# The sample's gates, output projection and norm2 in two halves of two tiles, the second beside the experts, and its queries in three passes

## The chip, the cores and the metric

One Trainium2 chip, one of its cores. The time is that of the whole launch on the device, in microseconds (us): a median over runs of the same kernel on the chip. The profile is one execution recorded by the hardware profiler.

## The reference, cut to what matters

Two layers work on two groups of tokens with shared weights: a context of 128 tokens ("prompt") and a sample of 512 tokens (four tiles of 128). All values are float32. Per layer and group:

```python
h = rms_norm(x, norm1) * (1 + sc1) + sh1
proj = h @ w_in                       # gates (3 x 1024), branch A, B, C inputs
ya, yb, yc = chunk_gating_mlp(...), hyena_branch(...), latent attention @ w_uv
ga, gb, gc = split(sigmoid(gates))
merged = ga * (ya @ w_branch_a) + gb * (yb @ w_branch_b) + gc * (yc @ w_branch_c)
x = x + g1 * (merged @ w_out)
h2 = rms_norm(x, norm2) * (1 + sc2) + sh2
q = h2 @ peer_wq                      # 8 heads x 2 halves x 128
# per head: top 16 of 128 keys twice, top 16 of the 256 sums -> 128 experts per token
a = gelu(einsum(peer_u[idx], h2)); y = einsum(g * a, peer_v[idx])
x = x + g2 * y
```

`w_in` is 1024 x 4448, `w_out` 1024 x 1024, `peer_wq` 1024 x 2048; `peer_u` and `peer_v` have 16384 rows of 1024 values, and every token picks its own 128 rows of each. A final norm ends both groups. The output projection and the gates are per token, so they can be computed for any two tiles of the sample apart from the others.

## The kernel before

The program consists of two streams that are woven into one instruction order per engine. The **expert stream** runs the retrieval: for tile t and expert e GpSimd gathers one row of `peer_u` and one of `peer_v` for each of 128 tokens (128 x 1024 values each, 0.52 MB) with an indirect DMA. For the prompt tile (`prompt_tile`) DVE forms the dot product (line 2074) and accumulates the v row, 18 slots later (`W_LAG`, lines 2114 and 2116). For the sample (`sample_tiles`) DVE forms the dot product and a diagonal matrix with the weight (line 2149), and TensorE accumulates `diag @ v_row` in two banks of PSUM (line 1318, two halves of 512 columns, 28 slots after the dot, `M_LAG`). u rows have a ring of 4 buffers, v rows 4 (prompt) or 6 (sample). After every 16 dots ScalarE takes the GELU of one head (line 1630). `select_part` picks the experts in five parts for each of four groups of two heads.

The **mixing stream** (`mix`, `queries`, `conditioning`, `last_norm`) does all else. Its order is the list `INSTS`: for each layer A (the conditioning, 24 weight chunks of 1 MiB), P (mixing of the prompt), its queries, S (mixing of the sample), and the queries of the sample in two passes: tile 0, then tiles 1, 2, 3. Each pass reads `peer_wq` anew in 8 chunks of 1 MiB. A turn is one bank of PSUM that TensorE fills and DVE or ScalarE takes; the turns of S rotate over seven banks, those of the queries over three.

In S a gate turn ("gate", b, t) yields 128 of the 1024 output columns of one gate for all 512 tokens: 8 products with a moving width of 512 (line 860, in `blocks_of`), and a branch turn 2, 2 or 4 products. ScalarE takes the sigmoid (line 1468), DVE multiplies and sums (lines 1862, 1866). There are 24 gate and 24 branch turns, then 8 turns of the output projection, after each of which DVE updates x (line 1873) and ScalarE squares it (line 1478), then norm2: a product with the averaging matrix (line 805), root, reciprocal (1690), eight scalings (1693) and eight shifts (1383). The first queries (line 867) need those. A float32 product is recorded as two passes.

Weights come by SP's queue into a ring of three slots of 1 MiB (`load`, line 685), in the order of `chunk_order`; a load waits until the chunk that held its slot has been used. The gates of S take 12 chunks of 1 MiB, the branches 4 times 0.5 and 4 times 0.5 MiB, the output projection 4 chunks of 1 MiB.

How the streams are woven stands in `cuts()`. Every expert step has a **slot**: the prompt stage of a layer has 174 (`PROMPT_SLOTS`; slots 0 to 19 are selection, dot e is at slot 20 + e), the sample stage 512 and some. S is laid on the prompt stage's slots by shares of a cost table (`cost`, `mix_share`): of its 2572 units 1228 stand before the first gate turn; the share is divided by 0.97 and multiplied by 174, and what comes out larger is put at slot 174. So the gates begin at slot 85 of the prompt stage. Behind slot 174 come the queries of tile 0 and then the sample stage: queries of tiles 1 to 3 at slots 17 to 156, the next layer's A at 157 to 252, P at 253 to 472, its queries at 473 to 508; in the last layer the final norms instead. Every engine follows this order, DVE and ScalarE with the mixing one slot later.

Of the kernel before, what the change touches and what calls it, by code (L numbers as in the profile page):

```python
# [92 lines left out]
QUERIES_S = [[Inst("Q", l, True, tiles) for tiles in ((0,), (1, 2, 3))] for l in range(LAYERS)]  # L93
# [3 lines left out]
                   for i in [ADAS[l], PROMPTS[l], QUERIES_P[l], SAMPLES[l]] + QUERIES_S[l]] + LASTS  # L97
# [15 lines left out]
def step_turns(m):  # L113
# [15 lines left out]
    return turns  # L129


def turn_order(i):
# [17 lines left out]
    if kind == "Q":  # L150
# [16 lines left out]
        return o  # L167
    s = kind == "S"
# [23 lines left out]
    for group in i.gate_groups():  # L192
        for b in range(3):
            for t in group:
                ring(("gate", b, t))
                if not s:
                    o.append((("gateb", b, t), None))
                ring(("branch", b, t))
    if not s:
        ring(("mt", 0), ("mt", 1))  # L200
    ring(*[("out", n) for n in range(4 * two)], "norm2")
# [3 lines left out]
RING = {"A": (0, 1, 2), "I": (0, 1, 2, 3, 4, 6, 7), "P": (0, 1, 2), "S": (0, 1, 2, 3, 4, 6, 7), "F": (0, 1, 2),  # L205
        "Q": (0, 1, 2)}


def turn_table():

    turns, places, used, at = {}, {}, [0] * 8, 0
    for i in INSTS:
        ring = 0
        for name, bank in turn_order(i):
# [4 lines left out]
            if bank == "ring":  # L219
                bank = RING[i.kind][ring % len(RING[i.kind])]  # L220
# [9 lines left out]
def bank_uses(last, bank):  # L230

    return max([n + 1 for (i, _), (b, n) in TURN.items() if b == bank and INSTS.index(i) <= INSTS.index(last)],
               default=0)


def chunk_order(i):
# [11 lines left out]
    if i.kind == "Q":  # L248
# [3 lines left out]
        return o  # L252
    take(("QK", 0), ("full", ("qk", i.NT - 1)))
# [13 lines left out]
    for n, group in enumerate(i.gate_groups()):  # L267
        last = group[-1]
        for b in range(3):
            if i.sample:  # L270
                take(("gate", b, n), ("full", ("gate", b, last)))
            else:
                take(("gate", b, n, 0), ("half", ("gate", b, n, 0)))
                take(("gate", b, n, 1), ("full", ("gate", b, last)))
            if b == 0:
                take(("ab", n), ("full", ("branch", 1, last)), 2)
        take(("c", n), ("full", ("branch", 2, last)))
    for n in range(D // CW):
# [2022 lines left out]
```

## Time and profile before

| | us |
|---|---|
| median of 3 runs | 4953.66 (4944.09 to 4954.17) |
| the profiled execution | 4948.02 |
| its span | 4946.0 |
| PE busy | 3994.3 (81%) |
| DVE busy | 3194.8 (65%) |
| GpSimd busy | 2500.0 (51%) |
| ScalarE busy | 599.3 (12%) |
| DMA moved | 1579.52 MB, 319 GB/s over the span |

The profile gives for each engine its busy time, and for a stretch also the TensorE clock that was granted (1 is full speed), the share of time in which the 16 DMA engines were busy and the rate at which they moved bytes. A wait is put down to what ended it. Lines are those of the kernel before. Layer 0's prompt stage comes first, its sample stage second, then both again for layer 1.

### The profile page before, as it was taken

The page shows a single profiled execution, that of the slowest core. Times are in us where ns is not written, and L with a number is a line of the kernel's source. Part 1 is how long each engine was busy: PE and PEld are TensorE (multiplying, and loading weights), DVE is VectorE, ACT ScalarE, POOL GpSimd, SP SyncE. Part 2 cuts the span into 40 slices and gives each one's busy share as a digit, 9 for nine tenths or more (in the row PEclk, how much of TensorE's full clock was granted, in tenths as well). Part 3 has the DMA queues.
Part 4 walks back from the last instruction along what each step waited for, and adds up shares of the span by engine and source line. Part 5 has one row for each costly group of instructions (what it writes and reads, how often), then busy time and mean ns, then how long its engine had stood idle before and what let it go on. Part 6 is the DMA issues. An engine that isn't in the chain of part 4 may idle for free.

```text
span 4946.0 us, 36846 instructions
## 1 busy us (share of the span) xinstructions
PE 3994.3 (81%) x10767; PEld 1782.0 (36%) x10767; DVE 3194.8 (65%) x7509; ACT 599.3 (12%) x1238; POOL 2500.0 (51%) x2570
## 2 busy tenths in 40 slices
PE   8889789767888886887778888987588777777777
PEld 4554343333333333443333433433233332322223
DVE  0256887647776556765655779774877876676763
ACT  1131330010000001010100314101000100000000
POOL 0002346415665555665555143551366677677774
PEclk9899899888999999999999989998799999999999
DMA  8545779848999999999999366994799999999997
GB/s 275 172 145 193 240 257 335 291 153 319 386 360 376 395 393 367 382 396 386 382 371 360 105 243 220 330 332 139 270 378 376 349 400 409 383 408 387 403 409 299
DMA packets 549494, 1579.52 MB, mean 319 GB/s; under 512 B 51168, under 2 KB 176688, under 8 KB 548018
## 3 DMA queue, kind: packets, MB, share of 16 engines
q0 software_dynamic: 368640, 1342.34, 71.7%
q1 hardware_dynamic: 180082, 234.68, 13.9%
q8 instruction: 90, 1.47, 0.1%
q14 instruction: 106, 0.87, 0.1%
q10 hardware_dynamic: 576, 0.16, 0.0%
HBM read 1574.21 MB, written 2.79 MB: 319 GB/s over the span
## 4 chain that ended last, share of the span: by engine, by line
DMA 34%; PE 22%; DVE 21%; POOL 12%; issue 7%; DVEq 2%; SPq 1%; ACT 1%; PEldq 0%; PEld 0%; ACTq 0%; POOLq 0%
DMA rows<-in_peer_u_dram,idx 30%; POOL rows L2182 10%; DVE rows L2074 8%; PE ps L1318 5%; PE ps L860 5%; PE ps L867 3%; DVE work L2116 3%; DMA rows<-in_peer_v_dram,idx 2%; PE ps L830 2%; POOL work L2182 2%; PE ps L900 1%; SPq L694 1%; DMA work<-in_peer_v_dram,idx 1%; DVEq L1951 1%; DVE work L1898 1%
## 5 line engine op out<-in xcount | busy, mean ns | idle before, releaser
L2182 POOL DMA_INDIRECT rows<-in_peer_u_dram,idx x1280 | 1250.4, 977 | 1526.8 <-DVE dots L2074 654.3
L2074 DVE CUSTOM_DVE_ANT_0 rows<-rows,ps 128x1024 f32<-128x1024 f32 x1024 | 1247.1, 1219 | 884.4 <-DMA rows<-in_peer_u_dram,idx 867.4
L1318 PE MATMUL ps<-rows,work 128*128 128x512 f32 x2736 | 1315.6, 614 | 283.9 <-DMA rows<-in_peer_v_dram,idx 256.5
L2182 POOL DMA_INDIRECT rows<-in_peer_v_dram,idx x940 | 928.0, 987 | 743.2 <-DVE work L2116 394.9
L1318 PEld LDWEIGHTS ps<-rows,work 128*128 128x128 f32 x2736 | 497.5, 194 | 1029.4 <-issue 814.8
L1318 PE MATMUL ps<-work 128*128 128x512 f32 x1360 | 659.2, 614 | 142.9 <-DMA work<-in_peer_v_dram,idx 127.2
L860 PE MATMUL ps<-h_s,ring 128*128 128x512 f32 x1024 | 473.0, 619 | 41.9 <-DVE work L1862 37.7
L1318 PEld LDWEIGHTS ps<-work 128*128 128x128 f32 x1360 | 246.0, 193 | 507.0 <-issue 391.8
L2074 DVE CUSTOM_DVE_ANT_0 rows<-rows,work 128x1024 f32<-128x1024 f32 x256 | 312.1, 1224 | 150.3 <-DMA rows<-in_peer_u_dram,idx 144.9
L2182 POOL DMA_INDIRECT work<-in_peer_v_dram,idx x340 | 320.8, 944 | 147.3 <-issue 87.5
L2149 DVE TENSOR_SCALAR work<-cst,acts,g_w 128x128 f32<-128x128 f32 x1024 | 366.9, 360 | 41.4 <-PE ps L1318 18.6
L2116 DVE SCALAR_TENSOR_TENSOR work<-rows,acts,work 128x1024 f32<-128x1024 f32 x254 | 325.5, 1282 | 15.7 <-DMA rows<-in_peer_v_dram,idx 11.0
L860 PEld LDWEIGHTS ps<-h_s,ring 128*128 128x128 f32 x1024 | 201.4, 199 | 307.5 <-issue 302.7
L860 PE MATMUL ps<-work,ring 128*128 128x512 f32 (+1 forms) x768 | 265.4, 498 | 38.6 <-DVE work L1866 30.4
L867 PE MATMUL ps<-ring,h_s 128*128 128x512 f32 x512 | 237.9, 611 | 21.4 <-ACT h_s L1383 21.4
L860 PEld LDWEIGHTS ps<-work,ring 128*128 128x128 f32 x768 | 128.8, 195 | 169.4 <-issue 123.6
L1630 ACT ACTIVATE acts<-dots 128x16 f32<-128x16 f32 x80 | 17.3, 216 | 1387.8 <-DVEq L2077 1387.7
L867 PE MATMUL ps<-ring,h_p 128*128 128x512 f32 x320 | 153.2, 628 | 23.8 <-DMA ring<-in_w_in_dram 18.0
L830 PE MATMUL ps<-ring,cond_t 128*2 128x256 f32 x768 | 169.8, 379 | 1.3 <-DVE work L1899 1.3
L867 PEld LDWEIGHTS ps<-ring,h_s 128*128 128x128 f32 x512 | 99.4, 197 | 143.2 <-issue 120.1
L1223 PE MATMUL ps<-turned,work 128*128 128x128 f32 x320 | 47.7, 297 | 88.6 <-ACT work L1502 74.2
L2074 DVE DVE_READ_ACCUMULATOR2_ANT dots<- 128x1 f32 x1280 | 105.3, 82 | 0.0
(292 smaller groups left out, 3213.4 us busy)
## 6 DMA issues: line engine op xcount, KB each, us to landing
ring<-in_w_in_dram SPq DMA_DIRECT2D x68, 1024.0 KB, 11.8
ring<-in_w_ada_dram SPq DMA_DIRECT2D x48, 1024.0 KB, 14.2
ring<-in_peer_wq_dram SPq DMA_DIRECT2D x48, 1024.0 KB, 5.2
rows<-in_peer_u_dram,idx POOLq DMA_INDIRECT x1280, 7.3
ring<-in_w_out_dram SPq DMA_DIRECT2D x16, 1024.0 KB, 13.3
rows<-in_peer_v_dram,idx POOLq DMA_INDIRECT x940, 7.3
ring<-in_tables_dram SPq DMA_DIRECT2D x10, 1024.0 KB, 8.0
ring<-in_w_in_dram SPq DMA_DIRECT2D x8, 832.0 KB, 9.3
```

The costliest lines, as they stand in the source:

```text
L694: sp.dma_start(dst, src).then_inc(params_in, 16)
L830: mm = pe.matmul(a[0:2, 0:CW], cond_t[:, 0:2, k], w[:, k, :], start=k == 0, stop=k == KC - 1)
L860: mm = pe.matmul(a[:, b * i.W:(b + 1) * i.W], w[:, at_w + k, c0 + b * P:c0 + (b + 1) * P], rhs[k], start=k == 0, stop=k == n_rhs - 1)
L867: mm = pe.matmul(a[:, :], lhs[4 * half + k], w[:, k, :], start=half + k == 0, stop=half * k == 3)
L900: mm = pe.matmul(a[:, 0:QK], v.h[:, k, j * P:(j + 1) * P], wqk[k // 4][:, k % 4, :], start=k == 0, stop=k == KC - 1)
L1318: mm = pe.matmul(y_acc[:, cols], diag[:, e % TOPK, :], v_row_of(t, e)[:, cols], start=e == 0, stop=e == EXPERTS - 1)
L1898: dve.match_replace(rep[k], value[:, 0:8], src[k], -3.0e38)
L1951: dve.drain()
L2074: dve.tensor_tensor_reduce(rows[:, s, :], rows[:, s, :], tok, 1.0, 0.0, ALU.mult, ALU.add, dots[:, e:e + 1]).then_inc(rows_u_free, 1)
L2116: ins = dve.scalar_tensor_tensor(y_p, v_row_of(t, e), acts[:, e:e + 1], y_p, ALU.mult, ALU.add)
L2149: dve.tensor_scalar(diag[:, e % TOPK, :], ident, acts[:, e:e + 1], g_w[:, t % 2, e:e + 1], ALU.mult, ALU.mult).then_inc(diag_ready, 1)
L2182: pool.indirect_dma_start(to, None, table, bass.IndirectOffsetOnAxis(ap=idx[:, t % 2, e:e + 1], axis=0)).then_inc(came, 16)
```

## The change

S ends now behind the attention. Its gates, output projection and norm2 become two pieces of a new kind G, one for tiles 0 and 1, one for tiles 2 and 3, each with a moving width of 256: a gate turn covers 256 output columns in two blocks of 8 products, so each piece has 12 gate turns, 12 branch turns, 4 turns of the output projection and norm2. Each piece loads all gate, branch and output weights (20 MiB). The first piece stays in the prompt stage: what stands before it is spread over a share of 0.77 (`S_SHARE`) of the slots, it takes the rest, so it starts at slot 138. The queries run in three passes: tile 0 behind the prompt stage as before, tile 1 at slots 17 to 58 of the sample stage, the second piece at 59 to 180 with three banks of PSUM and two gate buffers, tiles 2 and 3 at 181 to 240. `peer_wq` is read three times. The next layer's A moves to slots 241 to 316, P to 317 to 480, its queries to 481 to 508. The expert stream waits for the first piece's norm2 before tiles 0 and 1 and for the second's before tiles 2 and 3. Some buffers move, and the work area grows by 256 values per partition.

The diff, cut to its core:

```diff
+        if kind == "G":
+
+            self.W, self.NT, self.BPT = len(tiles) * P, len(tiles), 2
+        self.first = tiles[0] * P
...
-        return [(2 * n, 2 * n + 1) for n in range(4)] if self.sample else [(0,), (1,)]
+        return [(n,) for n in range(4 if self.sample else 2)]
+
+    def nth_norm(self, which):
+
+        return 0 if self.kind == "G" else which
...
-QUERIES_S = [[Inst("Q", l, True, tiles) for tiles in ((0,), (1, 2, 3))] for l in range(LAYERS)]
+HALVES = ((0, 1), (2, 3))
+GATES_S = [[Inst("G", l, True, tiles) for tiles in HALVES] for l in range(LAYERS)]
+QUERIES_S = [[Inst("Q", l, True, tiles) for tiles in ((0,), (1,), (2, 3))] for l in range(LAYERS)]
...
-                   for i in [ADAS[l], PROMPTS[l], QUERIES_P[l], SAMPLES[l]] + QUERIES_S[l]] + LASTS
+                   for i in (ADAS[l], PROMPTS[l], QUERIES_P[l], SAMPLES[l], GATES_S[l][0], QUERIES_S[l][0],
+                             QUERIES_S[l][1], GATES_S[l][1], QUERIES_S[l][2])] + LASTS
...
+def gates_order(i, ring, o):
+    for group in i.gate_groups():
+        for b in range(3):
+            for t in group:
+                ring(("gate", b, t))
+                if not i.sample:
+                    o.append((("gateb", b, t), None))
+                ring(("branch", b, t))
+    if not i.sample:
+        ring(("mt", 0), ("mt", 1))
+    ring(*[("out", n) for n in range(D // CW)], "norm2")
...
+def ring_of(i):
+
+    return (0, 1, 2) if i.kind == "G" and i.first else RING[i.kind]
...
+S_SHARE = 0.77
...
-        s, (q0, q1) = SAMPLES[l], QUERIES_S[l]
-        for place, share in mix_share(s):
-            o.append((slot_of(l, False, min(PROMPT_SLOTS, int(share / SPREAD * PROMPT_SLOTS))), place))
+        s, (g0, g1), (q0, q1, q2) = SAMPLES[l], GATES_S[l], QUERIES_S[l]
+        for i, lo, hi in ((s, 0, S_SHARE), (g0, S_SHARE, 1)):
+            for place, share in mix_share(i):
+                share = (lo + share * (hi - lo)) / SPREAD
+                o.append((slot_of(l, False, min(PROMPT_SLOTS, int(share * PROMPT_SLOTS))), place))
         done = slot_of(l, False, PROMPT_SLOTS)
         o += [(done, PLACE[q0, "begin"] - 1)] * 4
...
-        over(q1, 17, 156)
+        over(q1, 17, 58)
+        over(g1, 59, 180)
+        over(q2, 181, 240)
         if l + 1 < LAYERS:
             ada, pr, qp = ADAS[l + 1], PROMPTS[l + 1], QUERIES_P[l + 1]
-            over(ada, 157, 252)
-            over(pr, 253, 472)
-            over(qp, 473, 508)
+            over(ada, 241, 316)
+            over(pr, 317, 480)
+            over(qp, 481, 508)
             end = PLACE[SAMPLES[l + 1], "begin"] - 1
         else:
...
-                at = 160 if i.l == STILES else max(184, (i.l + 1) * EXPERTS + M_LAG + 12)
+                at = 244 if i.l == STILES else max(264 + 24 * (n - 1), (i.l + 1) * EXPERTS + M_LAG + 12)
...
-        WORK = 17792
+        WORK = 18048
...
+        at_g = []
+        for half, tiles in enumerate(HALVES):
+            v = Place()
+            at_g.append(v)
+            v.cols = slice(tiles[0] * P, (tiles[-1] + 1) * P)
+            width = len(tiles) * P
+            v.x, v.h, v.u, v.cv = x_s[:, :, v.cols], h_s[:, :, v.cols], at_s.u[:, :, v.cols], at_s.cv[:, :, v.cols]
+            v.m, v.sq2 = view(7424, KC, width), view(3328 if half else 9472, KC, width)
+            if half:
+
+                done = slice(0, width)
+                v.gate_s = [view(2048 + n * BANK, BANK) for n in range(2)]
+                v.gate_y = [at_s.u[:, :, done], at_s.cv[:, 0:2, done]]
+            else:
+                v.gate_s = [view(11520 + n * BANK, BANK) for n in range(3)]
+                v.gate_y = [view(13056 + n * BANK, 2, width) for n in range(2)]
+
...
-        h_ready = signal("h_ready", P=2 * KC, S=2 * KC)
...
+        sq_ready = signal("sq_ready", P=2 * KC, S=KC, G=KC, F=1)
+        root_ready = signal("root_ready", P=2, S=1, G=1, F=1)
+        scaled = signal("scaled", P=2 * KC, S=KC, G=KC)
+        h_ready = signal("h_ready", P=2 * KC, S=KC, G=KC)
...
+            def gates(i):
+                v = at(i)
                 slots = [(b, t) for group in i.gate_groups() for b in range(3) for t in group]
                 for r, (b, t) in enumerate(slots):
                     yield PLACE[i, ("gate" if i.sample else "gateb", b, t)]
                     a = full(i, ("gate", b, t))
...
-                                blocks_of(i, ("gate", b, t), arrived(i, ("gate", b, n)), t % 2 * P, h_k, KC)
+                                blocks_of(i, ("gate", b, t), arrived(i, ("gate", b, n)), 0, h_k, KC)
...
-                for n in range(4 * two):
+                for n in range(D // CW):
                     yield PLACE[i, ("out", n)]
                     if n == 0:
                         pe.wait_ge(merged_ready.sem, merged_ready.after(i, 1))
-                    blocks_of(i, ("out", n), arrived(i, ("out", n // two)), n % two * P, m_k, KC)
+                    blocks_of(i, ("out", n), arrived(i, ("out", n)), 0, m_k, KC)
                 yield PLACE[i, "norm2"]
...
-                mixed = SAMPLES[i.l] if i.sample else PROMPTS[i.l]
+                mixed = GATES_S[i.l][i.tiles[-1] // 2] if i.sample else PROMPTS[i.l]
...
-                                pe.wait_ge(bank_taken[b], bank_uses(SAMPLES[l], b))
-                            pe.wait_ge(h_ready.sem, h_ready.after(SAMPLES[l], 2 * KC))
+                                pe.wait_ge(bank_taken[b], bank_uses(GATES_S[l][0], b))
+                        if j % 2 == 0:
+                            pe.wait_ge(h_ready.sem, h_ready.after(GATES_S[l][j // 2], KC))
...
-                    if r >= 3:
-                        act.wait_ge(*taken_at(i, ("branch",) + slots[r - 3]))
-                    took(act.activation(v.gate_s[:, r % 3, :], a[:, :], ACT.Sigmoid), i, ("gate", b, t))
+                    ring = len(v.gate_s)
+                    if r >= ring:
+                        act.wait_ge(*taken_at(i, ("branch",) + slots[r - ring]))
+                    took(act.activation(v.gate_s[r % ring], a[:, :], ACT.Sigmoid), i, ("gate", b, t))
...
-                    out = flat2(v.m)[:, t * BANK:(t + 1) * BANK]
-                    dst = out if b == 0 else v.gate_y[:, r % 2, :]
-                    took(dve.tensor_tensor(dst, v.gate_s[:, r % 3, :], a[:, :], ALU.mult),
-                         i, ("branch", b, t))
+                    gate = v.gate_s[r % len(v.gate_s)].rearrange("p (b n) -> p b n", b=2)
+                    out = flat2(v.m)[:, t * BANK:(t + 1) * BANK].rearrange("p (b n) -> p b n", b=2)
+                    dst = out if b == 0 else v.gate_y[r % 2]
+                    took(dve.tensor_tensor(dst, gate, a, ALU.mult), i, ("branch", b, t))
                     dve.drain()
                     if b:
```

## Rows read from the trace of the kernel before

**Rows 1.** The page's costliest groups: count, busy us, mean ns, idle time before.
```profile
L2074 DVE CUSTOM_DVE_ANT_0 rows<-rows,ps 128x1024 f32<-128x1024 f32 x1024 | 1247.1, 1219 | 884.4 <-DMA rows<-in_peer_u_dram,idx 867.4
...
L2116 DVE SCALAR_TENSOR_TENSOR work<-rows,acts,work 128x1024 f32<-128x1024 f32 x254 | 325.5, 1282 | 15.7 <-DMA rows<-in_peer_v_dram,idx 11.0
```

**Rows 2.** Stretches: length, busy us (count) of PE, PEld, DVE, ACT, POOL; clock, DMA share, GB/s.
```profile
355.00:530.00 175.00, 155.71 (x419) 75.53 (x417) 123.31 (x258) 21.95 (x46) 55.98 (x49) 0.90 0.60 209
530.00:695.00 165.00, 135.44 (x443) 65.31 (x443) 144.15 (x281) 75.73 (x227) 65.63 (x67) 0.90 0.66 215
695.00:785.00 90.00, 89.40 (x209) 39.21 (x209) 63.33 (x82) 11.27 (x16) 53.42 (x48) 1.00 0.95 331
785.00:965.00 180.00, 144.43 (x308) 60.79 (x306) 131.37 (x163) 16.76 (x24) 101.47 (x90) 0.91 0.93 330
1600.00:1850.00 250.00, 208.91 (x606) 76.67 (x605) 134.25 (x298) 13.00 (x30) 141.76 (x151) 1.00 1.04 394
3560.00:3960.00 400.00, 340.97 (x863) 152.37 (x862) 305.61 (x936) 28.62 (x46) 255.58 (x272) 0.95 0.97 370
4080.00:4822.00 742.00, 558.75 (x1206) 207.77 (x1207) 513.76 (x1152) 38.38 (x56) 533.85 (x565) 0.98 1.01 400
```

**Rows 3.** Timeline of layer 0's prompt stage: start us, us, engine, line, operation.
```profile
327.19 0.75 DVE L2027 TENSOR_TENSOR rows<-top_p 128x256 f32<-128x256 f32 x2
...
397.37 1.68 POOL L2182 DMA_INDIRECT rows<-in_peer_u_dram,idx  x1 [37.15 <-DVE dots L2074]
...
696.26 0.22 ACT L1630 ACTIVATE acts<-dots 128x16 f32<-128x16 f32 x1
...
751.09 0.21 ACT L1630 ACTIVATE acts<-dots 128x16 f32<-128x16 f32 x1 [20.27 <-DVEq L2077]
...
937.63 0.21 ACT L1630 ACTIVATE acts<-dots 128x16 f32<-128x16 f32 x1 [35.44 <-DVEq L2077]
```

**Rows 4.** Waits of PE and of DVE from 695 to 965 us: total, times, longest.
```profile
PE ps L860 <- DVE work L1862: 20.4, 6, 5.2
...
DVE rows L2074 <- DMA rows<-in_peer_u_dram,idx: 62.2, 46, 4.2
```

**Rows 5.** Timeline behind the gates of layer 0, PE and GpSimd.
```profile
967.27 29.67 PE L860 MATMUL ps<-work,ring 128*128 128x512 f32 x64 [14.82 <-DVE work L1866]
...
1026.57 7.03 PE L805 MATMUL ps<-work,mean_w 128*128 128x512 f32 x16
...
1044.32 1.22 PE L867 MATMUL ps<-ring,h_s 128*128 128x512 f32 x1 [10.72 <-ACT h_s L1383]
...
1077.42 0.94 POOL L2182 DMA_INDIRECT rows<-in_peer_u_dram,idx  x1 [106.15 <-DVE idx L2067]
```

**Rows 6.** Groups of one shape: passes of 512 and of 256 columns, and weight loads.
```profile
L860 PE MATMUL ps<-h_s,ring 128*128 128x512 f32 x1024 | 473.0, 619 | 41.9 <-DVE work L1862 37.7
...
L908 PE MATMUL ps<-ring,h_s 128*128 128x256 f32 x128 | 28.9, 379 | 0.0
...
L908 PEld LDWEIGHTS ps<-ring,h_s 128*128 128x128 f32 x128 | 24.3, 190 | 5.4 <-issue 2.5
```

**Rows 7.** Timeline of ScalarE in both sample stages, the GELU of a head.
```profile
1555.34 0.22 ACT L1630 ACTIVATE acts<-dots 128x16 f32<-128x16 f32 x1 [1.49 <-DVEq L2077]
...
1875.65 0.22 ACT L1630 ACTIVATE acts<-dots 128x16 f32<-128x16 f32 x1 [0.50 <-DVEq L2077]
...
2579.34 0.22 ACT L1630 ACTIVATE acts<-dots 128x16 f32<-128x16 f32 x1 [13.46 <-DVEq L2077]
...
3532.39 0.22 ACT L1630 ACTIVATE acts<-dots 128x16 f32<-128x16 f32 x1 [24.49 <-DVEq L2077]
...
3953.86 0.21 ACT L1630 ACTIVATE acts<-dots 128x16 f32<-128x16 f32 x1 [1.49 <-DVEq L2077]
...
4207.58 0.22 ACT L1630 ACTIVATE acts<-dots 128x16 f32<-128x16 f32 x1 [1.55 <-DVEq L2077]
...
4800.80 0.22 ACT L1630 ACTIVATE acts<-dots 128x16 f32<-128x16 f32 x1 [40.70 <-DVEq L2077]
```

More of the change, by code:

```diff
@@ L167, in turn_order @@
         return o
+    if kind == "G":
+        gates_order(i, ring, o)
+        return o
     s = kind == "S"
@@ L191, in turn_order @@
         ring(*[(name, c) for name in "qKSTV" for c in range(2)], ("Y", 0))
[L192 to L198, printed above, removed]
     if not s:
-        ring(("mt", 0), ("mt", 1))
-    ring(*[("out", n) for n in range(4 * two)], "norm2")
-    return o
-RING = {"A": (0, 1, 2), "I": (0, 1, 2, 3, 4, 6, 7), "P": (0, 1, 2), "S": (0, 1, 2, 3, 4, 6, 7), "F": (0, 1, 2),
-        "Q": (0, 1, 2)}
+        gates_order(i, ring, o)
+    return o
+RING = {"A": (0, 1, 2), "I": (0, 1, 2, 3, 4, 6, 7), "P": (0, 1, 2), "S": (0, 1, 2, 3, 4, 6, 7), "G": (0, 1, 2, 3, 4, 6, 7),
+        "F": (0, 1, 2), "Q": (0, 1, 2)}
+def ring_of(i):
+    return (0, 1, 2) if i.kind == "G" and i.first else RING[i.kind]
 def turn_table():
@@ L233, in bank_uses, with gates_chunks @@
                default=0)
+def gates_chunks(i, take):
+    for n, group in enumerate(i.gate_groups()):
+        last = group[-1]
+        for b in range(3):
+            if i.sample:
+                take(("gate", b, n), ("full", ("gate", b, last)))
+            else:
+                take(("gate", b, n, 0), ("half", ("gate", b, n, 0)))
+                take(("gate", b, n, 1), ("full", ("gate", b, last)))
+            if b == 0:
+                take(("ab", n), ("full", ("branch", 1, last)), 2)
+        take(("c", n), ("full", ("branch", 2, last)))
+    for n in range(D // CW):
+        take(("out", n), ("full", ("out", n)))
 def chunk_order(i):
@@ L251, in chunk_order @@
             take(("pq", c, 1), ("full", ("pq", i.tiles[-1], c)))
+        return o
+    if i.kind == "G":
+        gates_chunks(i, take)
         return o
@@ L266, in chunk_order @@
         take("DFT", ("full", ("idft", 0)), 2)
[L267 to L278, printed above, removed]
-        take(("out", n), ("full", ("out", n * two + two - 1)))
+        gates_chunks(i, take)
     return o
@@ L313, in cost @@
     w = 4 if i.sample else 2
-    if not i.sample and kind in ("gate", "branch"):
+    if i.kind != "S" and kind in ("gate", "branch"):
         w = {"gate": 2, "branch": 4}[kind]
@@ L998, in mix @@
                     yield from prompt_attention(i)
-                pe.wait_ge(*taken_at(i, ("mix", two - 1)))
-                pe.wait_ge(yb_ready.sem, yb_ready.after(i, 1))
+                    yield from gates(i)
+            def gates(i):
+                v = at(i)
+                h_k = [v.h[:, k, :] for k in range(KC)]
+                mixed = SAMPLES[i.l] if i.sample else i
+                pe.wait_ge(*taken_at(mixed, ("mix", mixed.turns2() - 1)))
+                pe.wait_ge(yb_ready.sem, yb_ready.after(mixed, 1))
                 y_k = [[v.u[:, k, :] for k in range(2)], [v.cv[:, 2 + k, :] for k in range(2)],
@@ L1041, in mix @@
                     m_k = [v.m_t[:, k, :] for k in range(KC)]
-                for n in range(4 * two):
+                for n in range(D // CW):
                     yield PLACE[i, ("out", n)]
@@ L1274, in mixing @@
                         yield from queries(i)
+                    elif i.kind == "G":
+                        yield from gates(i)
                     else:
@@ L1473, in mix @@
                         took(act.copy(flat2(v.m_t)[:, half * 512:(half + 1) * 512], a[:, :]), i, ("mt", half))
-                for n in range(4 * two):
+                for n in range(D // CW):
                     yield PLACE[i, ("out", n)]
@@ L1619, in mixing @@
                         yield from queries(i)
+                    elif i.kind == "G":
+                        yield from gates(i)
                     else:
@@ L1997, in mixing @@
                         yield from queries(i)
+                    elif i.kind == "G":
+                        yield from gates(i)
                     elif i.kind != "A":
```

75 lines of the change are left out of this document (48 added, 27 removed).

## The prediction

> **What bounds the kernel now.** I read the page's costliest groups first [rows 1], then cut the span into stages and read each stage's busy time, DMA share and GB/s [rows 2]. The work has two kinds of stage, twice each. In a *prompt stage* the 128 expert slots of the one context tile run beside the whole mixing of the four sample tiles; in a *sample stage* the 512 expert slots of the four sample tiles run beside the queries and, in layer 0, the next layer's conditioning and prompt mixing. In layer 0 the prompt stage lasts from 327 to 1077 us [rows 3, 5], and layer 1 repeats the shape. The reader should see in [rows 2] that the sample stage moves 394 to 400 GB/s at a DMA share of 1.01 to 1.04 with next to nothing beside it, and 370 at 0.97 while the queries run: its clock is the gathers. A slot gathers two rows per partition, 1.05 MB. The prompt stage is mixed. Up to 695 us the DMA share is 0.60 to 0.66, and PE (0.89, then 0.82) and DVE (0.70, then 0.87) are the busy ones. During the gates (695 to 965) PE is at 0.99 at first; then PE waits 20.4 us for DVE, and DVE waits 62.2 us for u rows [rows 4]: the expert loop is late, not the gates. Last comes a part with no expert beside it: output projection, norm2, first queries, up to the first u gather of the sample stage at about 1077 us [rows 5].
>
> **Slot times, the measure of everything below.** GELU of one head runs once every 16 slots, so its start times are a clock. Prompt stage [rows 3]: slot 84 at 696.26, slot 100 at 751.09, slot 148 at 937.63, hence 3.43 us a slot and then 3.89. In the sample stages [rows 7] stands at slots 160, 256 and 480 of layer 0 and 16, 160, 256 and 480 of layer 1. Slots 0 to 20 (selection) take 70 us, from 327.19 to the first freed u row at 397.37; slots 20 to 84 then take 4.67 each, held back by the mixing.
>
> **Term 1, the exposed part, gain.** Output projection: 128 passes of 512 columns, the first 64 in 29.67 us, from 967.27 until norm2 at 1026.57 with some 2 us of other work between [rows 5]; for two tiles it is 128 passes of 256 columns. A pass of 512 columns takes 473.0/1024 = 462 ns, one of 256 columns with full weights 28.9/128 = 226 ns [rows 6]: half. So 57 us become 29, gain 28. norm2's 16 passes (7.03 us) gain 3.5. Between them and the first query pass at 1044.32 lie a root, a reciprocal, eight scalings and eight shifts, 10.7 us in which PE waits; half as wide they gain 3 to 4. Together 35 us a layer. The first queries stay as they are.
>
> **Term 2, gates and the slots, gain.** The mixing is laid out on the slots by cost shares. Now the gates begin at slot 85 (share 0.477 of 2572 cost units, divided by 0.97, of 174 slots); the change puts all before the gates on 0.77 of the stage, so they begin at slot 138. The first-half gates and branches are 12 x 16 + 64 = 256 products of two passes each, 512 x 0.22 (half the spacing of full-width passes, 7.03/16 in [rows 5]) = 113 us of PE, where now 24 gates and 24 branches need 225. But 53 more expert slots must pass before they start. Slots 20 to 138 at T us each: T is at least 2.6 (a sample slot with nothing beside it, 42.3/16, below) and at most 4.7 (slots 20 to 84). DVE needs, up to the gates, 123 + 144 us now [rows 2] and 53 x 2.6 more (dot 1.22 and v accumulation 1.28, [rows 1], and the small read behind a dot), some 405 us and not less; so T cannot go much under 3.2. I take T = 3.6, between the 3.43 and 3.89 that the loop shows when it alone is late, with fewer weights beside it but more DVE work. Then slot 138 is at 327 + 62 + 118 x 3.6 = 814 us; with 113 us of gates and 4 for the last merge, the output projection starts at 931 instead of 967: gain 36. With T = 3.4 it is 907 (gain 60), with T = 3.9 it is 966 (gain 1). The 12 gate chunks of 1 MiB are loaded in half the PE time, three slots ahead; with 4.2 MB per 28 us of PE that is 150 GB/s, under what is free once the u rows are through. **Terms 1 and 2: 71 us a layer, 142 in all**, bounds 36 and 95 a layer.
>
> **Term 3, the sample stage, cost.** Per layer the second half loads the same weights again: 12 gate chunks, 2 + 2 MiB for the branches, 4 for the output, 20 MiB = 21.0 MB; the third query pass reads 8 MiB = 8.4 MB again. What a byte costs here is read from two stretches at the same slots, 160 to 256: with the conditioning weights (24 chunks, 25.2 MB) 1875.65 - 1555.34 = 320.3 us, without them 4207.58 - 3953.86 = 253.7 [rows 7], which is 42.3 us for 16 slots. 66.6/25.2 = 2.65 us per MB. So the bytes cost 29.4 x 2.65 = 78 us a layer; nothing hides them, as the share is already about 1. Work with more than bytes costs more: the prompt mixing (about 31.5 MB with its parameters and the start of its queries) takes slots 256 to 480 from 593.2 to 703.7 us, 3.5 us per MB. The moved half has 328 products, 656 passes of 0.22 = 144 us of PE in 122 slots; four expert passes a slot already take 4 x 558.75/1206 = 1.85 us [rows 2], so PE needs 226 + 144 = 370 us while bytes alone ask for 323 + 56 = 379. Two engines are near full together, and a gate turn puts 7 us of PE into a single slot, behind which the expert products and then DVE's branch wait queue up. By the 3.5 us this half costs 73. The query pass costs its 22 us plus 5 for packing four turns into 41 slots and eight into 60: now twelve turns and one pass cost (3953.86 - 3532.39) - 9 x 42.3 = 41 us. Sum 100 a layer; lower bound 78, upper bound 140, if PE gets no busier than the 0.85 of 3560 to 3960 [rows 2] (370/0.85 = 435 against 323, and 28 for the query pass). In layer 0 prompt mixing is squeezed from 220 slots into 164; its latency chains (110 - 31.5 x 2.65 = 27 us of stalls) get a third denser: 8 us. **Term 3: 208 us.**
>
> **Moved without cost.** Sigmoids, merges and squares keep their element counts: 20 of DVE's products and sums a layer change place, under its waits for u rows. The second half's two gate buffers and three banks instead of three and seven bind ACT and PE to DVE within two turns; turns are 3 slots apart, so this is hidden unless DVE falls a turn behind. The later final norms of layer 1 end before the last tile's. SP's queue gets 32 more chunks a layer; ahead of the parameter loads of layer 1, which wait for the last query key (now by slot 240), stand the conditioning chunks that need those slots anyway.
>
> **Sum.** -142 + 208 = +66. The profiled execution took 4948.02 us (span 4946.0), 5.6 under the median of 4953.66; so 5014 by that execution and 5020 on the median, which I put down.
>
> **Rivals.**
> 1. *Faster.* The prompt stage contracts as intended: T = 3.4, gain 95 a layer, and the sample stage pays bytes alone, 78. 4954 - 190 + 156 = 4920. For it: DVE would be busy 405 of the 435 us from 355 on, 0.93, not far over today's 0.87; the conditioning's stretch ran at 394 GB/s with PE at 0.84. Against: PE and DVE carry much more beside the second half than beside the conditioning. It decides where T is under 3.5 and the moved half costs no more than 60.
> 2. *PE becomes the bound beside the experts*: 140 a layer. 4954 + 288 - 142 = 5100. For: 370 against 379 us. Against: the clock granted there is 0.95 to 1.00 and v rows come early when PE is late.
> 3. *The prompt stage hardly shortens*, since its expert loop, not the gates, ends last: T = 3.9, gain 36 a layer. 4954 - 72 + 208 = 5090. For: [rows 4].
> 4. *Half-width passes do not cost half.* If a weight load (24.3/128 = 190 ns, [rows 6]) could not hide under a pass of 256 columns, each of 656 passes a half would cost 190 ns more, 125 us in each of four places: 5020 + 500. The row of 226 ns speaks plainly against it. The Trainium skill, "TensorE: Matmul & The Clock Gate", section "Back-to-back issue gap", says that in a sustained stream load and product share the spacing, about 81 ns at 128 columns and 131 at 512; by an estimate from that page half the columns would cost 0.75 of the time. By that rule the time would lie between my forecast and this rival's; the trace has 0.49.
>
> **Chances.** Forecast 0.50 (4955 to 5065), rival 1 0.27, rival 2 0.13, rival 3 0.09, rival 4 0.01. The forecast ends slower in 0.44 and within 0.2% in 0.05, rival 1 faster in 0.22 and within 0.2% in 0.04, the rest slower: faster 0.23, same 0.09, slower 0.68. 0.2% (10 us) is about what a measurement of this kernel can tell from no change. The range takes in rivals 2 and 3 at their values, and rival 1 down to 30 us under its own: 4890 to 5105.
>
> **What would show it.** Output projection of layer 0 at 931 (907 by rival 1, 966 by rival 3) and of half length; first u gather of the sample stage at about 1006. In the sample stage slots 64 to 176 at 50 to 53 us per 16 instead of 42 to 47, PE near 0.9, share 1.0; 56 or more with a PE that never waits for v rows would be rival 2. Bytes up by 59 MB. The forecast is wrong if slots 20 to 138 run faster than one in 3.4 us, or if the second half costs nothing beyond a stretch that was already slow.

## The result

The changed kernel takes 4985.97 us (median of 4 runs, 4979.02 to 4992.10) against 4952.39 of the kernel before (4 runs beside it): a ratio of 1.0073, 95% interval 1.0058 to 1.0088. It is slower by 34 us between the medians, where 66 was forecast. The profiled execution has a span of 4986.1 us against 4946.0, so 40.1 us are to be found.

The line of the hardware queue from the page of the kernel before and from that of the changed kernel (queue, kind: packets, MB, share of 16 engines):

```profile
q1 hardware_dynamic: 180082, 234.68, 13.9%
```

```profile
q1 hardware_dynamic: 230386, 293.40, 17.2%
```

The hardware queue moved 293.40 MB where the kernel before moved 234.68: 58.7 MB more, 29.36 a layer, as counted.

The GELU of a head is again the clock (line 1715 now); the first two lines are the head at slot 36 and the one at slot 148 of layer 0's prompt stage, then slot 16 and slot 512 of each sample stage:

```profile
428.65 0.22 ACT L1715 ACTIVATE acts<-dots 128x16 f32<-128x16 f32 x1 [21.80 <-DVEq L2170]
...
875.18 0.22 ACT L1715 ACTIVATE acts<-dots 128x16 f32<-128x16 f32 x1 [3.82 <-DVEq L2170]
...
1071.91 0.21 ACT L1715 ACTIVATE acts<-dots 128x16 f32<-128x16 f32 x1 [24.50 <-DVEq L2170]
...
2703.41 0.22 ACT L1715 ACTIVATE acts<-dots 128x16 f32<-128x16 f32 x1 [27.63 <-DVEq L2170]
...
3492.22 0.22 ACT L1715 ACTIVATE acts<-dots 128x16 f32<-128x16 f32 x1 [24.49 <-DVEq L2170]
...
4923.52 0.22 ACT L1715 ACTIVATE acts<-dots 128x16 f32<-128x16 f32 x1 [40.74 <-DVEq L2170]
```

The same marks in the trace of the kernel before:

```profile
1125.48 0.22 ACT L1630 ACTIVATE acts<-dots 128x16 f32<-128x16 f32 x1 [24.50 <-DVEq L2077]
...
2681.96 0.21 ACT L1630 ACTIVATE acts<-dots 128x16 f32<-128x16 f32 x1 [28.79 <-DVEq L2077]
...
4883.65 0.22 ACT L1630 ACTIVATE acts<-dots 128x16 f32<-128x16 f32 x1 [41.69 <-DVEq L2077]
```

With slot 16 of layer 1 from [rows 7], 3532.39, the 40 us fall into four parts:

| stretch | before | changed | difference |
|---|---|---|---|
| start to sample slot 16, layer 0 | 1125.48 | 1071.91 | -53.6 |
| sample slots 16 to 512, layer 0 | 1556.5 | 1631.5 | +75.0 |
| to sample slot 16, layer 1 | 850.4 | 788.8 | -61.6 |
| sample slots 16 to 512, layer 1 | 1351.3 | 1431.3 | +80.0 |

So the change did what it says. It took 54 and 62 us out of the prompt stages (71 forecast) and put 75 and 80 into the sample stages (108 and 100 forecast).

The prompt stage's end in layer 0, PE and GpSimd, in the order of time: the first gate pass, the first output turn, norm2, the first query pass, the first u gather of the sample stage. They answer to [rows 5]:

```profile
827.84 1.35 PE L927 MATMUL ps<-h_s,ring 128*128 128x256 f32 x5
...
952.83 7.17 PE L927 MATMUL ps<-work,ring 128*128 128x256 f32 x32 [1.12 <-DVE work L1957]
...
981.00 3.62 PE L872 MATMUL ps<-work,mean_w 128*128 128x256 f32 x16
...
991.54 1.22 PE L934 MATMUL ps<-ring,h_s 128*128 128x512 f32 x1 [6.93 <-ACT h_s L1459]
...
1023.83 0.94 POOL L2275 DMA_INDIRECT rows<-in_peer_u_dram,idx  x1 [94.05 <-DVE idx L2160]
```

From the first output pass to the first query pass there were 77.1 us, now 38.7: 38.3 gained, where 35 were forecast. The projection alone, to norm2, went from 59.3 to 28.2. The output projection starts at 952.83 instead of 967.27, 14.4 earlier where 36 were forecast, and the first u gather stands at 1023.83 where 1006 was worked out.

The stretches of the changed kernel that answer to [rows 2] (columns as there): before the gates, the gates, and the second half's gates beside the experts of layer 0 and of layer 1:

```profile
430.00:550.00 120.00, 72.99 (x202) 33.61 (x200) 97.16 (x132) 4.91 (x9) 64.30 (x59) 0.75 0.85 304
550.00:760.00 210.00, 129.40 (x352) 61.73 (x352) 179.80 (x311) 58.08 (x164) 113.87 (x101) 0.77 0.76 262
828.00:952.00 124.00, 114.96 (x516) 99.51 (x516) 66.30 (x75) 11.77 (x17) 44.88 (x38) 0.97 0.86 297
1240.00:1380.00 140.00, 134.96 (x450) 84.89 (x449) 84.67 (x182) 14.04 (x18) 83.24 (x88) 1.00 1.04 397
3638.18:3841.75 203.57, 187.96 (x624) 117.47 (x622) 121.44 (x265) 19.52 (x25) 122.46 (x130) 0.98 1.03 396
```

Up to the gates PE is now busy for 0.61 of the time (0.61 and 0.62) while DVE is at 0.81 and 0.86, and the clock granted to TensorE there is 0.75 and 0.77 where it was 0.90 [rows 2]; no run tested what that lower clock costs. In the gates PE is at 0.93, where it was at 0.99 and then 0.80 [rows 2]. Beside the experts, in the last two lines, PE is at 0.96 and 0.92 of the time and the DMA share at 1.04 and 1.03: both are near full.

### The profile page after: what moved, and what is told of

The parts are those of the page before. It is cut to its first block, busy times and chain, and to the rows that moved or that the text cites. A ratio compares the mean times of both kernels' runs of the same rounds, so it can differ in the third digit from the quotient of the medians.

```text
span 4986.1 us, 39632 instructions
## 1 busy us (share of the span) xinstructions
PE 3982.1 (80%) x12079; PEld 2064.2 (41%) x12079; DVE 3200.5 (64%) x7543; ACT 625.4 (13%) x1286; POOL 2525.2 (51%) x2570
## 3 DMA queue, kind: packets, MB, share of 16 engines
q1 hardware_dynamic: 230386, 293.40, 17.2%
## 4 chain that ended last, share of the span: by engine, by line
DMA 32%; PE 27%; DVE 21%; POOL 9%; issue 5%; DVEq 2%; SPq 1%; ACT 1%; PEldq 0%; PEld 0%; ACTq 0%; POOLq 0%
DMA rows<-in_peer_u_dram,idx 24%; PE ps L1393 9%; PE ps L927 8%; POOL rows L2275 8%; DVE rows L2167 8%; PE ps L934 3%; DVE work L2209 3%; DMA rows<-in_peer_v_dram,idx 3%; PE ps L897 2%; DMA ring<-in_w_ada_dram 2%; DMA ring<-in_w_in_dram 2%; POOL work L2275 1%; SPq L753 1%; DMA work<-in_peer_v_dram,idx 1%; DVE work L1989 1%
## 5 line engine op out<-in xcount | busy, mean ns | idle before, releaser
L1393 PE MATMUL ps<-rows,work 128*128 128x512 f32 x2736 | 1287.4, 607 | 208.2 <-DMA rows<-in_peer_v_dram,idx 174.6
L2275 POOL DMA_INDIRECT rows<-in_peer_v_dram,idx x940 | 954.0, 1015 | 780.0 <-DVE work L2209 355.9
L1393 PE MATMUL ps<-work 128*128 128x512 f32 x1360 | 646.5, 608 | 103.2 <-DMA work<-in_peer_v_dram,idx 79.7
L927 PE MATMUL ps<-h_s,ring 128*128 128x256 f32 (+1 forms) x1792 | 464.6, 419 | 37.3 <-DMA ring<-in_w_in_dram 24.2
L927 PEld LDWEIGHTS ps<-h_s,ring 128*128 128x128 f32 x1792 | 346.5, 194 | 158.5 <-issue 90.7
L2242 DVE TENSOR_SCALAR work<-cst,acts,g_w 128x128 f32<-128x128 f32 x1024 | 366.5, 360 | 38.3 <-PE ps L1393 16.7
L927 PE MATMUL ps<-work,ring 128*128 128x256 f32 (+1 forms) x1280 | 265.6, 363 | 12.5 <-DVE work L1957 11.7
L927 PEld LDWEIGHTS ps<-work,ring 128*128 128x128 f32 x1280 | 226.9, 193 | 57.8 <-issue 16.8
L1715 ACT ACTIVATE acts<-dots 128x16 f32<-128x16 f32 x80 | 17.3, 216 | 1024.5 <-DVEq L2170 1024.4
L1954 DVE TENSOR_TENSOR work<-work,ps 128x512 f32<-128x512 f32 x60 | 41.0, 684 | 152.0 <-PE ps L927 79.1
L897 PEld LDWEIGHTS ps<-ring,cond_t 128*2 128x2 f32 x768 | 65.0, 87 | 144.7 <-DMA ring<-in_w_ada_dram 30.4
```

The costliest lines, as they stand in the source:

```text
L897: mm = pe.matmul(a[0:2, 0:CW], cond_t[:, 0:2, k], w[:, k, :], start=k == 0, stop=k == KC - 1)
L927: mm = pe.matmul(a[:, b * i.W:(b + 1) * i.W], w[:, at_w + k, c0 + b * P:c0 + (b + 1) * P], rhs[k], start=k == 0, stop=k == n_rhs - 1)
L1393: mm = pe.matmul(y_acc[:, cols], diag[:, e % TOPK, :], v_row_of(t, e)[:, cols], start=e == 0, stop=e == EXPERTS - 1)
L1715: act.activation(acts[:, h * TOPK:(h + 1) * TOPK], dots[:, h * TOPK:(h + 1) * TOPK], ACT.Gelu_apprx_tanh).then_inc(acts_ready, 1)
L1954: took(dve.tensor_tensor(dst, gate, a, ALU.mult), i, ("branch", b, t))
L2242: dve.tensor_scalar(diag[:, e % TOPK, :], ident, acts[:, e:e + 1], g_w[:, t % 2, e:e + 1], ALU.mult, ALU.mult).then_inc(diag_ready, 1)
```

## The experiments

Theory A, that of the prediction: the sample stage pays for re-read bytes and, on top, for a PE near full; the prompt stage is held by the expert loop. Rivals: bytes alone, or PE alone, in the sample stage; and the mixing as it is laid on the slots, not the loop, in the prompt stage. All times are medians; the kernel before, run beside each, took 4948 to 4953, and the changed kernel is taken as 4986.

### The second half with few bytes, with few products, and with neither

First run: in the second piece only, loads keep their number but not their size: one k tile in eight is loaded of the gate and output weights (of branch C one in four by the same lines, of branches A and B one in two by the same kind of edit where they are issued). The hardware queue moves 258.80 MB instead of 293.40, 17.3 MB less a layer, for which 2.65 us per MB would be 46 us. The products then read old weights.

```diff
             def load(i, name, src):
                 slot = slot_free(i, name)
+                if i.kind == "G" and i.first:
+                    src = src[:, 0:1, :]
```

> The second piece (tiles 2 and 3) loads only one k tile in eight of its gate and output chunks and one in four or two of its branch chunks, in the same number of loads, and multiplies what else lies in the slots: that part of the result is left out. It takes away some 18 MB a layer. If the re-read bytes are what the sample stage pays (2.65 us per MB), the time falls by about 97 us from the changed kernel's 4986, to 4889. If TensorE is what that stretch waits for, nothing or up to 10 us. If both are full at once, only down to TensorE's own need, 48 to 49 us per 16 slots instead of 52 in slots 64 to 176, about 55 us in all: 4930.

Second run: the loads as they were, but one product to each sum, so that the sums lack the rest. Of the piece's 328 products 64 stay.

```diff
             def blocks_of(i, name, w, c0, rhs, n_rhs, at_w=0, more=()):
...
+                if i.kind == "G" and i.first:
+                    n_rhs = 1
                 for b in range(i.BPT):
```

> The second piece keeps all its loads and makes one product of each sum of eight, four or two; the rest of these sums is left out. It takes about 116 us of TensorE a layer away. By bytes alone: 4980 to 4986, no change. By TensorE: about 100 us less or more. By both at once: slots 64 to 176 fall to the 49.5 us per 16 that the bytes ask for, and the long interval at slots 128 to 144 (62 to 65 us) goes back to about 50: 60 us less, 4925.

Third run: both edits.

> Both at once: few bytes and few products in the second piece, the rest left out. By bytes alone the same as without the bytes, 4889. By both at once about 125 us less, 4860, more than either alone, since then nothing of the piece is left but its turns.

| | time, us | sample slots 16 to 512, layer 0 | layer 1 | against the changed kernel's 1631.5 and 1431.3 |
|---|---|---|---|---|
| few bytes | 4933.17 (4930.24 to 4940.16) | 1599.9 | 1408.8 | -31.6, -22.5 |
| few products | 4973.85 (4962.90 to 4978.98) | 1625.0 | 1431.0 | -6.5, -0.3 |
| neither | 4878.09 (4876.96 to 4887.79) | 1580.7 | 1382.9 | -50.8, -48.4 |

One stretch of layer 1, slots 64 to 128, whose line for the changed kernel stands above (203.57 us long, PE busy 0.92, share 1.03, 396 GB/s). The same slots in the three runs, few bytes, few products, neither (columns as in [rows 2]):

```profile
3596.62:3787.84 191.22, 186.04 (x620) 117.37 (x618) 121.70 (x265) 19.52 (x25) 122.55 (x130) 0.99 0.97 366
```

```profile
3632.10:3835.02 202.92, 133.30 (x312) 54.40 (x312) 121.49 (x265) 19.52 (x25) 122.08 (x130) 0.99 1.03 397
```

```profile
3569.96:3744.01 174.05, 133.96 (x316) 56.58 (x315) 121.19 (x265) 19.52 (x26) 123.09 (x130) 0.97 1.03 405
```

Without the bytes these slots take 12 us less, PE goes to 0.97 and the rate falls to 366 GB/s: PE now holds the stretch, and of the 46 us that the bytes' price promised for the layer only 32 and 23 come. Without the products PE drops to 0.66, the rate stays at 397 GB/s and the slots take as long as before: the bytes hold it, and next to nothing is gained. Without both they take 30 us less, and the layers give back 51 and 48 us, the bytes' full price and 3 to 5 us more. The two demands lie over each other instead of adding up. "By both at once" forecast 4930, 4925 and 4860: it had the first and the third run within 3 and 18 us, but it gave the second 61 us, and 12 came.

The third query pass was tried in the same way, one k tile in four of the weights of tiles 2 and 3:

```diff
+                    ks = 1 if i.tiles == (2, 3) else 4
...
-                            load(i, ("pq", c, half), cols_of(peer_wq, l, c * BANK, BANK, half))
+                            load(i, ("pq", c, half), cols_of(peer_wq, l, c * BANK, BANK, half)[:, 0:ks, :])
```

> The changed kernel, its third query pass (tiles 2 and 3) with one k tile in four of its weight chunks, the rest of the sums multiplied with what else lies in the slots, so that part of the result is left out. 6.3 MB less in each layer. By bytes (2.65 us per MB) 33 us less: 4953. If the queries in that stretch (slots 181 to 240, TensorE at 0.96) wait for TensorE instead, under 15 us.

It took 4965.10 us (4958.53 to 4975.13), 21 less; the sample stages are 9.9 and 8.2 us shorter. The 6.3 MB a layer left out would be 16.7 us at 2.65, so about half of it comes, as in the first run. Neither of the two expectations holds. In slots 176 to 240 of layer 1 of that run PE is busy 192.17 of 196.72 us (0.98) at a DMA share of 0.96, so PE is the next thing behind the bytes here too; no run took products out of this pass.

### The second half spread over more slots

```diff
-        over(g1, 59, 180)
-        over(q2, 181, 240)
+        over(g1, 59, 196)
+        over(q2, 197, 240)
```

> The changed kernel with its second piece on slots 59 to 196 instead of 59 to 180 and the last queries on 197 to 240. The bytes are the same, so by bytes the time stays at 4986 within 6 us, and the long interval at the first output turn moves from slots 128 to 144 to 144 to 160. If TensorE, near full in the piece's gates, is what costs, up to 20 us less in all, unless the queries' tighter slots give it back.

4984.97 us (4980.04 to 4989.62): no change. The intervals of 16 slots behind slots 112, 128 and 144, in the changed kernel 54.1, 64.7 and 48.9 in layer 0, became 50.1, 54.2 and 54.1. The long interval at the first output turn is spread out, not saved. This one shift of 16 slots neither costs nor gives anything.

### The share of the slots before the gates

```diff
-S_SHARE = 0.77
+S_SHARE = 0.66
```

> The first piece starts earlier: what stands before the gates is laid on 0.66 of the prompt stage's slots instead of 0.77, so the gates begin at slot 118 instead of 138. If the expert loop ends the prompt stage (3.7 to 4 us a slot, whatever lies beside it), the output projection starts within 10 us of where it starts now and the time stays within 15 us of 4986. If the mixing ends it, it starts about 50 us earlier in each layer: 4890.

4925.61 us (4915.02 to 4931.64), 0.9944 of the kernel before (0.9924 to 0.9963): 60 us faster than the changed kernel as it was made. The prompt stages are 33.5 and 30.7 us shorter, the sample stages as they were (1635.3 and 1433.9). The head at slot 148, where the last dots are done, and norm2 in layer 0:

```profile
885.05 0.22 ACT L1715 ACTIVATE acts<-dots 128x16 f32<-128x16 f32 x1 [29.20 <-DVEq L2170]
...
946.87 1.46 PE L872 MATMUL ps<-work,mean_w 128*128 128x256 f32 x6
```

The experts were 10 us later there than in the changed kernel (885.05 against 875.18) and norm2 34 us earlier (946.87 against 981.00). So with 0.77 the mixing ended the stage. Both expectations missed: the output projection starts at 915.22, 38 us earlier and not 50, and the time falls by 60 and not by 96. That the gates which start earlier meet slots that still gather is a likely reason.

With a share of 0.58:

> What stands before the gates on 0.58 of the slots: the gates begin at slot 104. 0.66 made the prompt stage 33 and 31 us shorter than 0.77 with the expert slots 10 us later. If the mixing still ends the stage, another 15 to 30 us a layer: 4870 to 4895. If the experts end it now (128 dots at 3.7 to 4 us and 18 slots of v sums behind them, up to about 930), 0 to 10 us: 4910 to 4925.

4937.72 us (4931.90 to 4953.22), 12 more than at 0.66. Slot 148 is reached at 903.11 there, 18 us later than at 0.66, and the sample's slot 16 at 1043.68 instead of 1038.43. The first output pass of layer 0, with what PE waited for, at 0.66 and at 0.58:

```profile
915.22 5.06 PE L927 MATMUL ps<-work,ring 128*128 128x256 f32 x11 [7.96 <-DVE work L1957]
```

```profile
920.41 23.42 PE L927 MATMUL ps<-work,ring 128*128 128x256 f32 x96 [38.18 <-DVE work L1957]
```

At 0.58 PE stands 38 us before its output projection until DVE, which has the late expert slots between, has made the last sum. Now the experts end the stage. Of the three shares tried 0.66 is the best; where between 0.58 and 0.77 the best point lies was not sought with this lag.

The same idea on the kernel before, its gates at slot 71 instead of 85:

```diff
         for place, share in mix_share(s):
+            share = share * 0.4 / 0.4775 if share < 0.4775 else 0.4 + (share - 0.4775) * 0.6 / 0.5225
```

> The kernel before with its gates at slot 71 instead of 85 (what stands before them on 0.40 of the stage instead of 0.4775). If a layout that lets the mixing end earlier is all that the share of 0.66 brought to the changed kernel, this one gains as well, 15 to 30 us a layer: 4890 to 4920. If the kernel before is held by the expert loop in its gates, as the prediction read it, its slots just move and it stays within 10 us of 4952.

4987.99 us (4987.21 to 4991.80), 1.0072 (1.0055 to 1.0090): slower by 35 us, against both expectations. Its prompt stages end 19.7 and 18.1 us later (1145.14 and 868.5 against 1125.48 and 850.4). The kernel before has no such gain. In layer 0 its gates begin 14 us earlier (682.39 against 696.00) and its output projection 20 us later (987.46 against 967.27), while slots 84 to 148 take 3.83 us each against 3.77. A likely reason, not tested by itself: 14 slots fewer before the gates are 14 more in a stretch where the loop already is late.

### The lag of the v gathers

GpSimd issues the u gather of slot n and then the v gather of slot n - 16. That v gather needs a v buffer which DVE frees in slot n - 2, and the u gather of slot n + 1 stands behind it on GpSimd's queue.

```diff
-V_LAG_P = 16
+V_LAG_P = 18
```

On the kernel before:

> The kernel before with its prompt v gathers issued 18 slots behind the u gathers instead of 16. Now GpSimd's next u gather stands behind a v gather that waits for the v sum of two slots ago, so a u row has two slots to land. Theory of the prediction (the expert loop is late and holds the gates): with one slot more for each u row the slots of the gates fall from 3.9 toward the 2.6 to 3.1 us of DVE's own work, the gates then run at PE's pace, and the prompt stage is 20 to 35 us shorter in each layer: 4890 to 4915. Rival (the mixing laid out on the slots ends the prompt stage): under 10 us, since the output projection starts when PE has finished the gates.

It takes 4874.36 us (4870.30 to 4877.13), 0.9840 of the kernel before (0.9822 to 0.9857). Heads at slots 84, 100 and 148 in that run, and the first output pass:

```profile
689.97 0.21 ACT L1630 ACTIVATE acts<-dots 128x16 f32<-128x16 f32 x1
...
730.13 0.22 ACT L1630 ACTIVATE acts<-dots 128x16 f32<-128x16 f32 x1 [5.60 <-DVEq L2077]
...
891.34 0.21 ACT L1630 ACTIVATE acts<-dots 128x16 f32<-128x16 f32 x1 [2.17 <-DVEq L2077]
...
929.72 27.73 PE L860 MATMUL ps<-work,ring 128*128 128x512 f32 x64 [1.56 <-DVE work L1866]
```

They answer to [rows 3, 5]. Slots 84 to 100 take 40.2 us instead of 54.8, 2.51 a slot, about DVE's dot and sum alone (1.22 + 1.28); slots 100 to 148 take 3.36 a slot instead of 3.89; the output projection starts at 929.72 instead of 967.27. The waits from 695 to 930 us (total, times, longest), which answer to [rows 4]:

```profile
PE ps L860 <- DMA ring<-in_w_branch_c_dram: 10.8, 3, 3.7
...
DVE work L1862 <- PE ps L860: 29.6, 14, 6.0
...
DVE rows L2074 <- DMA rows<-in_peer_u_dram,idx: 1.1, 3, 0.4
...
POOL rows L2182 <- DVE work L2116: 19.6, 10, 5.8
```

The same wait of GpSimd in the kernel before, from 695 to 965 us:

```profile
POOL rows L2182 <- DVE work L2116: 88.7, 59, 4.8
```

GpSimd's 88.7 us behind DVE's v sums are 19.6, and DVE's 62.2 us for u rows [rows 4] are 1.1. Now the gates are late: DVE waits 29.6 us for PE, and PE 10.8 us for its weights. What follows: the prediction's reading of the gates, that the loop was late and not the gates, was right, and it was one queue's order that made it late.

On the changed kernel:

> The changed kernel with the same lag of 18. Theory of the prediction: its gates start only at slot 138, so it gains more than the kernel before, 40 us or more in each layer: 4900. Rival: before the gates DVE is the busy engine (0.84 from 430 to 760 us), and a u row that lands earlier gives 0 to 10 us a layer: 4970 to 4986.

4938.95 us (4931.89 to 4941.33): 47 us less than the changed kernel, under what A said (80) and over what the rival said (up to 16). Its prompt stages end 26.5 and 25.0 us earlier. Slots 36 to 132 take 3.76 us each instead of 4.04; DVE's waits for u rows from 430 to 830 us, in the changed kernel and in this run:

```profile
DVE rows L2167 <- DMA rows<-in_peer_u_dram,idx: 32.6, 24, 3.1
```

```profile
DVE rows L2167 <- DMA rows<-in_peer_u_dram,idx: 1.0, 3, 0.4
```

That wait is gone as well. From 550 to 760 us DVE is busy 190.68 us of 210 in this run, 0.91, where it was 0.86: what is left there is DVE's own work. With a lag of 18 in both kernels the change costs 65 us instead of 34.

### Both together

The lag of 18 with a share of 0.66 and of 0.71:

```diff
-V_LAG_P = 16
+V_LAG_P = 18
...
-S_SHARE = 0.77
+S_SHARE = 0.66
```

> The changed kernel with v gathers 18 slots behind and what stands before the gates on 0.66 of the slots. The share of 0.66 alone brought 60 us to the changed kernel, the lag 47 to it and 78 to the kernel before (4874). If the two gains add up, since one lets the mixing end earlier and the other makes the slots before it shorter, 4880; then the moved half just about pays its 80 us a layer in the sample stage, and no more. If they are the same gain, 4925.

> The same with a share of 0.71, between the two: with shorter slots the point where the experts end the stage together with the mixing should lie later than 0.66. 4870 to 4900 if so, and under the time with 0.66; above it by 10 to 25 us if the mixing still ends the stage.

With 0.66 it takes 4891.23 us (4889.68 to 4893.20), 0.9884 (0.9867 to 0.9900); with 0.71, 4900.51 (4896.66 to 4906.86), 9 us more than with 0.66. The two gains nearly add up, 95 of 107 us. The best point did not move up to 0.71, against what was expected. The sample's slot 16 of layer 0 is reached at 1021.54, 65 us before the kernel before with a lag of 18 (1086.23), and its sample stages cost 72 and 76 us more (1628.9 and 1431.0 against 1556.8 and 1355.5). At the best share tried the change loses 17 us to the kernel before with the same lag, whose own shares were not laid out anew.

| | v lag 16 | v lag 18 |
|---|---|---|
| kernel before | 4952 | **4874** |
| changed, share 0.77 | 4986 | 4939 |
| changed, share 0.71 | | 4901 |
| changed, share 0.66 | 4926 | 4891 |
| changed, share 0.58 | 4938 | |

The fastest kernel of this study is the one before with its v gathers two slots later.

## Why the prediction was right, and where its sizes were off

**Direction and main mechanism: right.** The forecast was slower, by a prompt stage that gives less than the sample stage takes. It measured 54 to 62 us given and 75 to 80 taken. Both sizes were too large, and since one is a gain and the other a cost, half of the error in the cost is hidden in the total: that the total is no further off is luck.

**Term 1 (exposed part): right**, 38 us in layer 0 against 35.

**Term 2 (gates and slots): too large.** The gates began at 827.84 where 814 was worked out: T was (827.84 - 394.51)/118 = 3.67 against 3.6, which makes 9 us, and slot 20 came 5 us later (its u gather at 394.51, not at 389: the sum took 62 us for slots 0 to 20 where its own row gives 70 [rows 3]). T was not even: slots 20 to 36 took (428.65 - 394.51)/16 = 2.1 us each, slots 36 to 148 (875.18 - 428.65)/112 = 3.99. The gates took 125 us against 117: PE waits 8.7 us in them for their own chunks, which now feed half as many columns each:

```profile
PE ps L927 <- DMA ring<-in_w_in_dram: 8.7, 3, 3.9
```

The prediction held that three slots ahead would cover this. Together these are 22 us of gain too many in layer 0. In the prediction's own sum the mixing ends the stage, 117 us behind slot 138, but it took the share of 0.77 as given. The run with 0.66 shows 33 and 31 us a layer that were the layout's, more than the miss itself.

**Term 3 (sample stage): too large, 100 a layer where 75 and 80 were measured.** What was added to the bytes (29.36 MB at 2.65 us, 78) did not show in the total: 22 us for PE's load, a denser query pass and a gate turn's burst, and 8 us for the squeezed prompt mixing. Only layer 0 has that squeeze, and it pays 75 where layer 1 pays 80, so no extra cost of it shows. The step that went wrong is the sum itself. A PE near full was priced on top of full queues; the three runs show that the two lie over each other: with the bytes gone, PE still asks for 19 (50.8 - 31.6) and 26 us (48.4 - 22.5) of what the layers gave back without both, and with the products gone the bytes ask for nearly all of it.

That the total equals the price of the bytes is in part luck, as the slots of layer 1 show. The heads at slots 176 and 256 of the changed kernel (slot 64 is at 3638.18):

```profile
4000.72 0.22 ACT L1715 ACTIVATE acts<-dots 128x16 f32<-128x16 f32 x1
...
4245.06 0.21 ACT L1715 ACTIVATE acts<-dots 128x16 f32<-128x16 f32 x1 [1.24 <-DVEq L2170]
```

Slots 64 to 176 take 51.8 us per 16 (layer 0: 52.1), inside the 50 to 53 that were forecast for the moved half. Over the bare 42.3 us these seven intervals cost 66 us, not far under the 73 put down for the half. Beside it the query passes (slots 16 to 64 and 176 to 256) cost 19 and 33 us, 52 together, where the one pass before cost 41: 11 more, and 27 were put down. The borders are rough, since weights are fetched ahead, but the larger part of the surplus was at the query passes: the half took more than the 56 us of its bytes, the third pass less than the 22 us of its own.

**Rivals.** Rival 4 is out. The gates, and the branches with the output passes, of the samples, by shape (groups as in [rows 6]):

```profile
L927 PE MATMUL ps<-h_s,ring 128*128 128x256 f32 x1536 | 348.1, 386 | 20.9 <-DMA ring<-in_w_in_dram 18.2 <-DVE work L1990 2.8
...
L927 PE MATMUL ps<-work,ring 128*128 128x256 f32 x1024 | 236.0, 385 | 11.7 <-DVE work L1957 11.7
```

That is 348.1/1536 = 227 ns and 236.0/1024 = 230 ns against 462 for 512 columns, a half again. The 0.75 estimated from the Trainium skill, "TensorE: Matmul & The Clock Gate", section "Back-to-back issue gap", does not show in this kernel.

Rival 1 had the total of the sample stage right (78) and the prompt stage wrong (95). Rival 3 was right that the loop is late, and its 36 us is under the 54 to 62 measured. Rival 2 is out at full size: 140 would have needed PE to hold the stretch.

In sum the prompt stages gave 115 us where 142 were forecast, and the sample stages took 155 where 208 were: 27 too much gain and 53 too much cost, which is the 26 between +66 and +40.

**What stays open.** With few products the time is 12 us under the changed kernel's, though its sample stage of layer 1 is not shorter; 6.5 us of it lie in the sample stage of layer 0, the rest is near what two runs differ by. Why layer 0 takes 75 and layer 1 80 for the same bytes stays open. So does what the kernel before would take with its shares laid out anew at a lag of 18.

## What to carry to other kernels

Halving what each weight load feeds moves work, but it doubles the weights: where the stage that takes the work is full of bytes, price the bytes at the stage's own marginal rate, and do not simply add a second full engine on top of them; but do not expect that leaving the bytes out gives the same sum back, since PE was close behind them here. Before moving work out of a stage, look at what makes its loop late; here an order of two gathers on one queue cost 78 us, three times what the move brought at the best layout tried (26), and with that order changed the move lost 17. And when a woven stage gets shorter on one side, lay the shares out anew: the same change is 34 us slower or 26 us faster by that one number.

## What the runs showed of the hardware that was not expected

A stretch can have PE at 0.96 of the time at a clock of 1.00 and the DMA engines at a share of 1.04 with 397 GB/s, for 140 us; the sample stages that hold such stretches became longer by 75 and 80 us for 29.36 MB, 2.6 and 2.7 us per MB. A u or v gather of 0.52 MB landed in 7.3 us at the median in the kernel before, so a queue that lets the next one go one slot (2.5 us) later than it could leaves DVE waiting: mending it took 0.92 us off a slot in slots 84 to 100 and 0.53 in 100 to 148.
